# The router of a mixture-of-experts layer: its work put in another order on TensorE, ScalarE and VectorE

### Which function is being tuned?

```
t = h.reshape(b * s, d)                      # 256 x 1024, after an rmsnorm
logits = (t @ w_router).astype(jnp.float32)  # 256 x 8
top_v, top_i = lax.top_k(logits, TOP_K)      # TOP_K = 2
gates = jax.nn.softmax(top_v, axis=-1)
combine = jnp.sum(jax.nn.one_hot(top_i, N_EXPERTS) * gates[..., None], axis=1)
out = jnp.zeros_like(t)
for e in range(N_EXPERTS):                   # 8 experts, hidden width 3584
    out = out + combine[:, e:e + 1] * swiglu(t, wg[e], wu[e], wd[e])
```

### What does the change do?

TensorE transposes three banks of `hm`, runs one 256-column matmul whose result is not used (`keep_busy`), does the sums of `rp`, and then the fourth bank's transposes and another such matmul; `gather` waits for banks 0 and 1 ahead of its first half and for 2 and 3 ahead of its second. ScalarE rounds two quarters instead of four ahead of the evictions of `hm`, does the Exp behind all four evictions, and puts the other two quarters between and around the two halves of `gathered`. VectorE forms slots, counts and the first `sel_t` ahead of the shares, interleaves quarters and halves of `low_tokens`, and forms the shares last. The three register reads go behind this work.

```diff
+            def router_transposes(i):            # one bank of hm: 4 transposes
+                g, t = divmod(i, 2)
...
-            for g in range(2):
-                router_transposes(g)
+            for i in range(3):
+                router_transposes(i)
+            G.wait_drained(pe, "nrm6")
+            keep_busy("nrm6", 1)
             W(pe, "r1", 0)
...
             G.filled(pe.matmul(rp[:, 2 * NE:3 * NE], ones, selr[:, 1, :], start=False, stop=True), "rp")
+            router_transposes(3)
+            keep_busy("nrm6", 1)
             G.wait_drained(pe, "rp")
-            most = pe.value_load(cnt_i[0:1, 0:1])
-            for i in range(4):
-                G.wait_drained(pe, "hm", i)
...
-            gather(0, M1)
+            def have_tokens(kb):
+                if kb % 4 == 0:
+                    for i in (0, 1) if kb == 0 else (2, 3):
+                        G.wait_drained(pe, "hm", i)
+            gather(0, M1, have_tokens)
+            most = pe.value_load(cnt_i[0:1, 0:1])
...
-            high(0, 0, M1, w_full, before_moe, False)
+            high(0, 0, M1, w_full, before_moe, False, range(0, 2))
             for i in range(4):
-                if i == 3:
-                    W(act, "r2", 0, 1)
-                    act.activation(comb..., comb..., ACT.Exp).then_inc(sems["rt"], 1)
                 evac("hm", i, ...)
-            G.wait_drained(act, "rp")
-            most = act.value_load(cnt_i[0:1, 0:1])
+            W(act, "r2", 0, 1)
+            act.activation(comb..., comb..., ACT.Exp).then_inc(sems["rt"], 1)
+            high(0, 0, M1, w_full, before_moe, False, range(2, 3))
...
-            gathered(0, M1)
+            gathered(0, M1, range(0, 1))
+            high(0, 0, M1, w_full, before_moe, False, range(3, 4))
+            gathered(0, M1, range(1, 2))
+            G.wait_drained(act, "rp")
+            most = act.value_load(cnt_i[0:1, 0:1])
...
             W(dve, "r1", 0)
-            W(dve, "rt", 0)
-            (the five operations of the shares)
+            def shares():
+                W(dve, "rt", 0)
+                (the five operations of the shares)
             G.wait_full(dve, "rp")
...
-            G.wait_drained(dve, "rp")
-            most = dve.value_load(cnt_i[0:1, 0:1])
...
             select(0, 0, None, M1)
-            expert_low(0, 0, M1)
-            low_tokens(0, M1)
+            expert_low(0, 0, M1, range(0, 2))
+            low_tokens(0, M1, range(0, 1))
+            expert_low(0, 0, M1, range(2, 3))
+            low_tokens(0, M1, range(1, 2))
+            expert_low(0, 0, M1, range(3, 4))
+            shares()
+            G.wait_drained(dve, "rp")
+            most = dve.value_load(cnt_i[0:1, 0:1])
```

More of the change, by code:

```diff
@@ L1035, in router_rows @@
                 return mm
[L1037 to L1043, removed]
+            def router_transposes(i):
+                g, t = divmod(i, 2)
+                G.wait_free(pe, "hm", i)
+                for k in range(4):
+                    mm = pe.transpose(bank[G.bank("hm", i)][:, k * P:(k + 1) * P],
+                                      xg[:, 4 * g + k, t * P:(t + 1) * P], ident)
+                G.filled(mm, "hm", i)
             G.wait_free(pe, "rl")
@@ L1059, in _, with gather @@
             G.filled(pe.matmul(rp[:, 2 * NE:3 * NE], ones, selr[:, 1, :], start=False, stop=True), "rp")
+            router_transposes(3)
+            keep_busy("nrm6", 1)
             G.wait_drained(pe, "rp")
-            most = pe.value_load(cnt_i[0:1, 0:1])
-            for i in range(4):
-                G.wait_drained(pe, "hm", i)
-            def gather(it, m):
+            def gather(it, m, have=None):
                 pe.wait_ge(m["sel"], it * 2 + 2)
                 for kb in range(KB):
+                    if have:
+                        have(kb)
                     for t in range(2):
@@ L1135, in moe @@
                     mm.then_inc(m["sc"], 1)
-            gather(0, M1)
+            def have_tokens(kb):
+                if kb % 4 == 0:
+                    for i in (0, 1) if kb == 0 else (2, 3):
+                        G.wait_drained(pe, "hm", i)
+            assert not {G.bank("hm", 2), G.bank("hm", 3)} & {4, 5}
+            gather(0, M1, have_tokens)
+            most = pe.value_load(cnt_i[0:1, 0:1])
             with pe.Fori(0, NE - 1) as e:
@@ L1528, in _, with high @@
             mem_attention(1, 5, 4, 3)
-            def high(it, u, m, full, base, reuse=True):
+            def high(it, u, m, full, base, reuse=True, quarters=range(4)):
                 s = moe_slot[u % MSLOT]
                 act.wait_ge(full[s], it * 96 + 32 * (base[s] + u // MSLOT + 1))
-                for q in range(4):
+                for q in quarters:
                     if reuse:
@@ L1540, in _, with gathered @@
             W(act, "rc", 6)
-            high(0, 0, M1, w_full, before_moe, False)
+            high(0, 0, M1, w_full, before_moe, False, range(0, 2))
             for i in range(4):
-                if i == 3:
-                    W(act, "r2", 0, 1)
-                    act.activation(comb.rearrange("p t e -> p (t e)"), comb.rearrange("p t e -> p (t e)"), ACT.Exp)\
-                        .then_inc(sems["rt"], 1)
                 evac("hm", i, hm[:, i % 2, (i // 2) * 512:(i // 2 + 1) * 512], scale=rcol[:, 0, i % 2:i % 2 + 1], width=512)
-            G.wait_drained(act, "rp")
-            most = act.value_load(cnt_i[0:1, 0:1])
-            def gathered(it, m):
-                for b in range(2):
+            W(act, "r2", 0, 1)
+            act.activation(comb.rearrange("p t e -> p (t e)"), comb.rearrange("p t e -> p (t e)"), ACT.Exp)\
+                .then_inc(sems["rt"], 1)
+            high(0, 0, M1, w_full, before_moe, False, range(2, 3))
+            def gathered(it, m, halves=range(2)):
+                for b in halves:
                     act.wait_ge(m["gat"], it * 2 + b + 1)
@@ L2128, in _ @@
             W(dve, "r1", 0)
-            W(dve, "rt", 0)
[L2130 to L2134, removed]
+            def shares():
+                W(dve, "rt", 0)
+                dlink(dve.tensor_tensor(comb2, comb2, sel2, ALU.mult))
+                dlink(dve.tensor_reduce(den, comb, AX.X, ALU.add))
+                dlink(dve.reciprocal(den, den))
+                for t in range(2):
+                    dlink(dve.tensor_scalar(comb[:, t, :], comb[:, t, :], den[:, t:t + 1], None, ALU.mult))
             G.wait_full(dve, "rp")
@@ L2148, in select, with low_tokens @@
                                       ALU.is_equal, ALU.mult).then_inc(m["sel"], 1)
-            def low_tokens(it, m):
-                for b in range(2):
+            def low_tokens(it, m, halves=range(2)):
+                for b in halves:
                     a = slice(4 * b * CAP, 4 * (b + 1) * CAP)
@@ L2155, in low_tokens, with expert_low @@
                         .then_inc(m["glo"], 1)
-            def expert_low(it, u, m):
-                for q in range(4):
+            def expert_low(it, u, m, quarters=range(4)):
+                for q in quarters:
                     dve.wait_ge(m["hi"], (it * NU + u) * 4 + q + 1)
```

### What does the profiler show before the change?

The page is one execution under the profiler, slowest core; times in us unless marked ns, Lnnn a source line. Parts: engine busy times, 40 slices in busy tenths (PEclk is TensorE's granted clock), DMA queues, the critical chain, the costliest instruction groups (busy, mean ns, idle before and its releaser), DMA issues.

```text
span 2428.9 us, 39534 instructions
## 1 busy us (share of the span) xinstructions
PE 2369.4 (98%) x14946; PEld 2029.7 (84%) x14946; DVE 1940.1 (80%) x2656; ACT 1520.9 (63%) x2066; POOL 0.8 (0%) x6
## 2 busy tenths in 40 slices
PE   8999999999899999999999999999999999999998
PEld 7999999999877676767777777776989999999998
DVE  6766787986588888989898989898796877786664
ACT  5655443555487777778787878687645553645552
POOL 0000000000000000000000000000000000000000
PEclk9999999999899999999999999999899999999999
DMA  9433778555489898989898989899233668423440
GB/s 371 166 147 139 308 297 323 208 226 211 187 321 351 335 348 328 366 307 369 309 364 309 369 309 363 332 347 364 105 125 119 223 261 313 157 105 139 174 157 18
DMA packets 88269, 623.65 MB, mean 257 GB/s; under 512 B 9764, under 2 KB 11464, under 8 KB 13384
## 3 DMA queue, kind: packets, MB, share of 16 engines
q1 hardware_dynamic: 87600, 621.28, 66.9%
q10 hardware_dynamic: 536, 0.53, 0.1%
HBM read 620.72 MB, written 1.05 MB: 256 GB/s over the span
## 4 chain that ended last, share of the span: by engine, by line
PE 91%; DVE 5%; ACT 2%; issue 1%; DMA 0%; SPq 0%; ACTq 0%; DVEq 0%
PE bank L653 14%; PE bank L651 14%; PE bank L652 14%; PE bank L671 10%; PE bank L675 9%; PE bank L672 9%; PE bank L872 2%; PE bank L871 2%; PE bank L869 2%; DVE ring_r L1694 2%; PE bank L1133 1%; PE bank L1070 1%; PE bank L1206 1%; PE bank L1081 1%; DVE ring L1679 1%
## 5 line engine op out<-in xcount | busy, mean ns | idle before, releaser
L1694 DVE TENSOR_TENSOR ring_r<-ring,ring_r 128x1024 fp32r<-128x1024 f32 x402 | 489.3, 1222 | 184.3 <-ACT ring_r L1283 183.8
L1283 ACT ACTIVATE ring_r<-ring 128x1024 fp32r<-128x1024 f32 x402 | 423.0, 1056 | 307.1 <-PE bank L675 134.2
L671 PE MATMUL bank<-XH,ring_r 128*128 128x256 f32 x2000 | 493.0, 284 | 1.9 <-DVE ring_r L1694 1.9
L672 PE MATMUL bank<-XH,ring_r 128*128 128x256 f32 x2000 | 490.5, 283 | 0.0
L2161 DVE TENSOR_TENSOR ring_r<-ring,Z_r 128x1024 fp32r<-128x1024 f32 x336 | 411.0, 1225 | 50.7 <-ACT Z_r L1537 50.7
L2161 DVE TENSOR_TENSOR ring_r<-ring,mhat_r 128x1024 fp32r<-128x1024 f32 x336 | 407.9, 1221 | 38.5 <-ACT mhat_r L1537 36.9
L1537 ACT ACTIVATE mhat_r<-ring 128x1024 fp32r<-128x1024 f32 x336 | 356.0, 1062 | 109.8 <-PE bank L653 107.8
L1537 ACT ACTIVATE Z_r<-ring 128x1024 fp32r<-128x1024 f32 x336 | 356.2, 1061 | 104.3 <-PE bank L653 104.3
L671 PEld LDWEIGHTS bank<-XH,ring_r 128*128 128x128 f32 x2000 | 383.7, 192 | 3.2 <-DVE ring_r L1694 2.7
L672 PEld LDWEIGHTS bank<-XH,ring_r 128*128 128x128 f32 x2000 | 383.8, 192 | 0.1
L652 PE MATMUL bank<-ring_r,xn_r 128*96 128x512 f32 x896 | 351.6, 392 | 0.0
(11 more groups left out here) (342 smaller groups left out, 3614.7 us busy)
## 6 DMA issues: line engine op xcount, KB each, us to landing
ring<-in_experts SPq DMA_DIRECT2D x336, 1024.0 KB, 6.8
ring<-in_stream SPq DMA_DIRECT2D x245, 1024.0 KB, 7.3
ring<-in_stream SPq DMA_DIRECT2D x8, 512.0 KB, 6.0
xT<-in_xT SPq DMA_DIRECT2D x2, 512.0 KB, 4.6
mhat<-in_memT SPq DMA_DIRECT2D x1, 1024.0 KB, 16.2
swap<-in_early SPq DMA_DIRECT2D x1, 1024.0 KB, 18.1
swap<-in_late SPq DMA_DIRECT2D x1, 1024.0 KB, 10.0
out_T<-xn SPq DMA_DIRECT2D x8, 128.0 KB, 2.0
```

What stands on the lines that cost most here:

```text
L671: pe.matmul(dst, hi[:, a], x_hi(kb), start=(n == 0), stop=False)
L672: pe.matmul(dst, lo[:, a], x_hi(kb), start=False, stop=False)
L1283: act.activation(wh(Q), raw(Q), ACT.Copy).then_inc(sems["whi"], 1)
L1694: dve.tensor_tensor(raw(Q, ring_r), raw(Q), wh(Q).bitcast(F32), ALU.subtract).then_inc(sems["wlo"], 1)
```

### What were the times without the change?

| | |
|---|---|
| median of three executions | 2432.22 us (2430.48 to 2433.8) |
| the profiled execution's own time | 2430.69 us |
| its span in the profile | 2428.9 us |
| PE, DVE, ACT busy, share of the span | 98%, 80%, 63% |
| mean granted TensorE clock | 0.986 |
| logits, `L1032` x28, begin | 645.06 us |
| mean of one rounding of a quarter, `L1537` (ScalarE) | 1.06 us |
| mean of one rest of a quarter, `L2161` (VectorE) | 1.22 us |
| first evictions of `hm`, `L1328` x3 | 653.47 us, 1.82 us in all |
| last `gathered` (ScalarE), last `low_tokens` (VectorE) before `moe` | 666.86 us, 0.49 us; 667.38 us, 0.56 us |

### Did it help?

New time over old: 0.997, so close to no change.

The changed kernel takes 2424.53 us in the median of eight executions (2423.66 to 2426.03), the kernel before 2431.93 (2430.48 to 2433.8): 7.4 us less, a ratio of 0.997 with a 95% interval of 0.9961 to 0.998. The profiled execution took 2425.74 us, with a span of 2423.9 and a mean granted clock of 0.987.

The account below looks back on a forecast made before the run. The prediction took TensorE to bound the program. It weighed gains of 7.1 us (gather at full clock) and 4.6 us (at 0.50) to 6.4 us, forecasting 2425.8 us, within 2423.3 to 2429.3.

Parts of the forecast that it names:

- the Exp, the division and a register read leave the path: At the router, VectorE no longer waits for the Exp; sums end near 654.0, gather starts near 655.4 instead of 660.02 us.
- the gather at full clock, 3.7 us: First gather, with 0.5 us or less of idle time before it, runs at full clock and ends near 659.2 us.
- weighed to 6.4 us: First expert's earlier start: gains of 7.1 us at full clock and 4.6 us at half, weighed to 6.4 us.
- the full-clock case: Gather at full clock ends near 659.2 us; the first expert starts near 661.0, 7.1 us earlier.
- The half-clock case: Narrow sums draw the clock to 0.50; gather ends near 662.3, first expert starts near 663.5, a gain of 4.6 us.
- The reason given for full clock, little idle time: Ahead of the first gather only 0.5 us or less of idle time was expected, hence full clock.
- ScalarE now has the eviction, the table load, the Exp and two quarters there: At the router, ScalarE's work there, two quarters taking 2.1 us, ends with both gathered halves near 660.2 us.
- the shares behind the last quarter cost VectorE 1.7 us, which its slack holds: In the first unit, the shares moved behind the last quarter take about 1.7 us of VectorE, held by its slack.
- the later stages move with TensorE: Stages behind the first expert's start follow TensorE and move with it; no separate size given.
- The way to no gain: Postponed quarters and shares make TensorE wait inside the first units, gather also at 0.50: all given back, 2434 us.

### Why was the prediction right, and which size in it was off?

The main cause of the 7.4 us: VectorE formed the first expert's routing matrix behind the shares, and so behind the Exp, which stood on ScalarE behind four rounded quarters, three evictions and a table load. TensorE stood idle for 5.96 us ahead of the gather and ran it at half clock, in 6.81 us instead of 3.78. The change makes the matrix ahead of the shares; the Exp itself comes no earlier (11.53 us after the logits' start, before 11.54). With only the shares put back ahead of it, the changed kernel took 2429.1 us, 4.6 more than with the change (2424.5), and in the profiles 5.61 of the 7.64 us gained by the second expert's gather were gone; with VectorE's new order alone the kernel before went from 2431.8 to 2428.1. The rest needs TensorE to start without the fourth eviction, which stood behind the Exp too: with VectorE's order alone TensorE still waited 3.59 us for it. With TensorE's edits added to VectorE's, and ScalarE as before, the kernel took 2425.2 us, 2.9 less. How much of this 2.9 is the gather in two halves and how much the two unused matmuls was not measured apart.

- Step "the Exp, the division and a register read leave the path": right. From the logits to the gather's start it took 10.27 us instead of 14.96, and the idle time fell from 5.96 to 0.34 us. The forecast was a start near 655.4; it was 655.71 with logits 0.38 us later. For slots, counts and matrix it had 1.32 us from the end of the sums (of this only the matrix's 0.57 stands in a row shown), and the trace has 1.17 (654.44 to 655.61).
- Step "the gather at full clock, 3.7 us": the profiled execution shows it, 3.78 instead of 6.81 us. This is 3.03 of the 7.62 us by which the first expert starts earlier after the logits; 4.69 are the earlier gather, and 0.10 is given back behind it. Filling the idle time of the kernel before with 11 unused matmuls gave the same 3.78 us gather, but only 2.2 us in the median, with an interval that reaches no change.
- Step "weighed to 6.4 us": this is the term that was mis-sized. The two cases, 7.1 us at full clock and 4.6 at half, were weighed toward half by 0.7; measured were 7.4 us, the full-clock case. The profiled expert began at 660.84 where that case had 661.0. The half-clock case would have been 2427.6 us, and none of the eight executions is above 2426.03. Its condition was that the eight-column sums draw the clock down to 0.50. In the profile the clock was at 0.50 already in the microsecond from 652, before the sums began at 653.01, and back at 1.00 in the one from 654, before the gather.
- The reason given for full clock, little idle time, was incomplete. Without the two unused matmuls the idle time ahead of the gather was 0.77 us, and still the gather took 5.41 us, for the most part at half clock; the median was 2427.4, with executions from 2423.2 to 2430.5. With ScalarE's old order there was no idle time there, and the profiled gather took 5.70 us. The changed kernel's eight executions all lie within 2.4 us. The prediction gave the two unused matmuls no term, and leaving them out cost 2.9 us in the median. That this is the clock of the gather is not shown: the profiled execution without them, at 2423.99 us, had the half-clock gather and was still one of the fastest.
- Step "ScalarE now has the eviction, the table load, the Exp and two quarters there": the forecast of its end, 660.2, came out at 660.01, which is 0.57 us less when counted from the logits. The new order itself is worth little, 0.7 us in the median and 1.8 in the mean: with ScalarE as before, the changed kernel took 2425.2 us.
- Step "the shares behind the last quarter cost VectorE 1.7 us, which its slack holds": right, though with the register read behind them they took 2.05 us (661.74 to 663.79). From the first expert's start to the second gather it is 102.65 us, before 102.67.
- Step "the later stages move with TensorE": right through the experts (988.26 and 988.22 us). In the profiled executions 2.20 us went behind them, in untouched code. The medians show the whole gain.
- The way to no gain, quarters and shares that make TensorE wait inside the first units, did not come about: from the first expert's start to the second gather the trace has no such wait.

### What carries over to other kernels?

Ask of every result on the path which of its inputs it needs; here a routing matrix stood behind shares that are first read a stage later, and one block of five small operations on the wrong side cost 4.6 us, though its work takes 1.1. When TensorE waits, count the wait and the half-clock work behind it as two prices: filling the idle time alone, which saves only the second, gave back 2.2 of 7.4 us, and not clear of the noise. A variant whose executions spread over 7 us is to be judged by many times and not by its one profile; here only one of the executions near 2430.5 us has a profile, and most of what made it slow has no cause shown.

### What did the runs show of the hardware?

The granted clock of the gather was not set by the idle time ahead of it alone. It was 0.50 at the gather's start after 5.96, 4.22 and 3.59 us of idle time, and also in one execution with none, where TensorE had done transposes, eight-column sums and unused 256-column matmuls, at 0.50 from 652 to 662 us. A fall without idle time stands in the kernel before too, in a stretch of logits and transposes ahead of the sums, where PE is marked busy throughout:

```profile
650.00:651.00 1.00, 1.00 (x7) 1.00 (x6) 0.88 (x4) 1.00 (x2) 0.00 (x0) 0.50 0.99 410
```

So a busy PE in the profile doesn't mean a full clock. What makes the clock fall in such a stretch no run here isolates. One kernel, the changed one without its two unused matmuls, took 2423.2 us at a mean clock of 0.988 in one execution and 2430.5 at 0.984 in another. The Trainium skill, page "TensorE: Matmul & The Clock Gate", section "What's actually happening", says that the activity monitor runs free of the kernel's start, so that the same kernel meets it at another point each time. The spread of these executions fits that, though no trace here shows the monitor itself.

A half-clock stretch can also move and not vanish: in the profile of the kernel before with 11 unused matmuls, where the gather kept its clock, the first expert ran at 0.56 from 666 to 669 us, and the stretch to the second gather took 1.53 us longer.

In the changed kernel the table load ahead of the Exp took 1.28 us (655.67 to 656.95), the Exp began 0.02 us later, and the load began 0.01 us behind the eviction (654.97 and 0.69 us). The Trainium skill, page "ScalarE: Activation LUTs", section "What ACT_TABLE_LOAD costs", has about 1283 ns for the load, which agrees, and 1380 ns more for a drain, of which this trace shows nothing; the measurement decides.
